# Selected keys projected with the compressed keys and values in the first loop, and the order of loads and products behind it

### What does this kernel compute?

```python
def hybrid_mixer(u, w_in, ...):                      # u: 1024 tokens x 1024, float32
    q_a, kc, vc, ks, vs, kw, vw, g_a, q_b, k_b, v_b, gate_a, gate_b = jnp.split(u @ w_in, split_offsets(), axis=-1)
    # nsa: compressed blocks (kc, vc through a two-layer MLP with gelu), selected blocks (ks, vs), window 512 (kw, vw)
    o_a = nsa_attention(q_a, kc, vc, ks, vs, kw, vw, g_a, ...)
    o_b = banded_attention(q_b, k_b, v_b, slopes, 128, sinks)
    merged = sigmoid(gate_a) * (o_a @ w_branch_a) + sigmoid(gate_b) * (o_b @ w_branch_b)
    return merged @ w_out
h = layer_norm(alpha * x + hybrid_mixer(x, ...), ln1_g, ln1_b)
out = layer_norm(alpha * h + square(relu(h @ w_up)) @ w_down, ln2_g, ln2_b)
```

### Which lines change?

The compressed keys' and values' weights and the selected keys' weights are packed into one array of 384 columns, loaded in five pieces into places of their own (`f_raw`, `f_hi`, `f_lo`), and the loop over landing tiles makes all three products. The units kv0 to kv3 and ks leave the ring, and kw moves ahead of cmp_w1. The window keys are projected right behind the values. PSUM banks, the idle products in the loop and the order of the splits are changed to fit.

```diff
-UNITS = ([(f"kv{i}", 2, 2 * P) for i in range(KT // 2)] + [("kb", KT, P)]
-         + [(f"q{i}", KT // 2, HALF) for i in range(4)] + [(f"v{i}", KT // 2, VALUE_COLS) for i in range(2)]
-         + [(f"cmp_w1_{i}", CT // 2, CMP_HIDDEN) for i in range(4)] + [("kw", KT, P), ("ks", KT, P)]
+
+
+FIRST_COLS = (COL_KC, COL_VC, COL_KS)
+FIRST = [(0, 1), (1, 2), (2, 4), (4, 6), (6, 8)]
+FIRST_OF = [i for i, (k0, k1) in enumerate(FIRST) for _ in range(k0, k1)]
+UNITS = ([("kb", KT, P)]
+         + [(f"q{i}", KT // 2, HALF) for i in range(4)] + [(f"v{i}", KT // 2, VALUE_COLS) for i in range(2)] + [("kw", KT, P)]
+         + [(f"cmp_w1_{i}", CT // 2, CMP_HIDDEN) for i in range(4)]
...
-INPUT_READ = U["ks"]
+INPUT_READ = U["kw"]
...
-RAW_RING = ([(3 + 8 * i, 0, LAST) for i in range(5)] + [(67, INPUT_READ + 6, LAST), (WINDOW_KEYS_AT, U["out0"], LAST)]
+RAW_RING = ([(3 + 8 * i, 0, LAST) for i in range(5)] + [(67, U["gate0"], LAST), (WINDOW_KEYS_AT, U["out0"], LAST)]
...
-            return {"scores": {"maxima": n if n == KV * R else n - 1, "piece": HIDDEN_PIECES, "ks_low": 4 * KV if first_slc else 0,
-                               "kw_low": n > KV * R, "cmp_low": u["kind"] == "wc"},
+            return {"scores": {"maxima": n - 1, "piece": HIDDEN_PIECES, "ks_low": 4 * KV if first_slc else 0,
+                               "kw_low": n >= KV * R, "cmp_low": u["kind"] == "wc"},
...
-        return {"project_kw": lambda: {"piece": HIDDEN_PIECES, **split(U["kw"], 1)},
-                "project_ks": lambda: {"project_kw": 1, **split(U["ks"], 1)},
+        return {"project_kw": lambda: {},
...
-                "ks_high": lambda: {"project_ks": n // (2 * KV) + 1},
+                "ks_high": lambda: {"project_kw": 1},
...
-                "kw_high": lambda: {"project_kw": 1}, "kw_low": lambda: {"kw_high": 1},
+                "kw_high": lambda: {"piece": HIDDEN_PIECES}, "kw_low": lambda: {"kw_high": 1},
...
-                "piece": lambda: {"project_ks": 2 * (gate >= 0), **split(PIECE_UNITS[n // 4], n % 4 // 2),
+                "piece": lambda: {"project_kw": 1, **split(PIECE_UNITS[n // 4], n % 4 // 2),
...
+    f_raw = sb("f_raw", 194, [P, KT, len(FIRST_COLS) * P])
+    f_lo = sb("f_lo", 194, [P, KT, len(FIRST_COLS) * P], F32R)
+    f_hi = sb("f_hi", 147, [P, KT, len(FIRST_COLS) * P], F32R)
...
-    KC_BANK, VC_BANK, KB_BANK, Q_BANK, HIDDEN_BANK = 0, 2, 4, (5, 6), 7
-    QT_BANK = {"swa": 4, "nsa": 7}
-    GT_BANK, CMP_BANK, KW_BANK, KS_BANK = 4, 4, 2, 5
+    KC_BANK, VC_BANK, KB_BANK, Q_BANK, HIDDEN_BANK = 0, 2, 4, (7, 4), 7
+    QT_BANK = {"swa": 7, "nsa": 4}
+    GT_BANK, CMP_BANK, KW_BANK, KS_BANK = 4, 4, 0, 5
...
-    VALUES = [((3,), 5), ((4,), 6), ((0, 1, 2), 1), ((5,), 2), ((6,), 0), ((7,), 1)]
+    VALUES = [((3,), 1), ((4,), 2), ((0, 1, 2), 3), ((5,), 0), ((6,), 1), ((7,), 2)]
...
-                load_unit(U["kv0"] + k // 2)
+            k0, k1 = FIRST[FIRST_OF[k]]
+            if k == k0 and cols.start == 0:
+                sp.dma_start(f_raw[:, k0:k1, :], first_weights[FIRST_OF[k]]).then_inc(f_loaded[FIRST_OF[k]], 16)
...
-                split(U["kv0"] + k // 2)
+            k0, k1 = FIRST[FIRST_OF[k]]
+            if k == k0 and cols.start == 0:
+                act.wait_ge(f_loaded[FIRST_OF[k]], 16)
+                act.activation(f_hi[:, k0:k1, :], f_raw[:, k0:k1, :], ACT.Copy).then_inc(f_hi_ready, 1)
...
-        split(U["cmp_w1_0"])
+        split(U["kw"])
...
+                act.wait_ge(unit_done, INPUT_READ + 1)
+                act.wait_ge(own_copied, 2)
                 keys_high("slc", KS_BANK + half, [copy], half)
             elif kind == "kw_high":
-                act.wait_ge(unit_done, U["kw"] + 1)
+                act.wait_ge(unit_done, U["cmp_w1_3"] + 1)
...
-        for name in ("q0", "q1", "q2", "q3"):
+        for name in ("q0", "q1", "q2"):
             split(U[name])
-        dve.wait_ge(unit_done, U["kb"])
+        dve.wait_ge(first_done, 1)
         blocks(0)
+        keys_low("swa", KB_BANK)
+        split(U["q3"])
         split(U["v0"])
-        keys_low("swa", KB_BANK)
         split(U["v1"])
         blocks(1)
         blocks_low(0)
-        split(U["cmp_w1_0"])
+        split(U["kw"])
...
-            n, t = U["kv0"] + k // 2, k % 2
             edges = [slice(c, c + HALF) for c in range(cols.start, cols.stop, HALF)]
-            for kind, bank in enumerate((KC_BANK, VC_BANK)):
-                columns = slice(kind * P, (kind + 1) * P)
-                outs = [ps[:, bank + c.start // HALF, :] for c in edges]
-
-                for hi_w, hi_x in ((True, True), (False, True), (True, False)):
-                    if kind == 0 and hi_x:
-                        if hi_w:
-                            pe.wait_ge(w_hi_ready, 2 * n + t + 1)
-                            pe.wait_ge(xh_ready, part + 1)
-                        else:
-                            weights_ready(n, t)
-                    elif kind == 0:
-                        pe.wait_ge(xl_ready, part + 1)
-                    for to, c in zip(outs, edges):
-                        done = pe.matmul(to, (hi_of if hi_w else lo_of)(n)[:, t, columns], (xh if hi_x else xl)[:, k, c],
-                                         start=k == 0 and hi_w and hi_x, stop=k == KT - 1 and not hi_x)
-            if t == 1:
-                done.then_inc(unit_done, 1)
+            for hi_w, hi_x in ((True, True), (False, True), (True, False)):
+                if hi_w and hi_x:
+                    pe.wait_ge(f_hi_ready, FIRST_OF[k] + 1)
+                    pe.wait_ge(xh_ready, part + 1)
+                elif hi_x:
+                    pe.wait_ge(f_lo_ready, FIRST_OF[k] + 1)
+                else:
+                    pe.wait_ge(xl_ready, part + 1)
+                for kind, bank in enumerate((KC_BANK, VC_BANK, KS_BANK)):
+                    for c in edges:
+                        done = pe.matmul(ps[:, bank + c.start // HALF, :], (f_hi if hi_w else f_lo)[:, k, kind * P:(kind + 1) * P],
+                                         (xh if hi_x else xl)[:, k, c], start=k == 0 and hi_w and hi_x,
+                                         stop=k == KT - 1 and not hi_x)
             if part < 2:
-                stay_warm(6)
+                stay_warm(4 - 2 * part)
+        done.then_inc(first_done, 1)
         project_keys(U["kb"], [ps[:, KB_BANK, 0:SWA_KEYS]], SWA0, SWA_KEYS).then_inc(unit_done, 1)
 
 
         for i in range(4):
             n = U["q0"] + i
+            if i == 2:
+                pe.wait_ge(k_lo_ready["swa"], 2 * KV)
             for t in range(KT // 2):
                 weights_ready(n, t)
                 k = (i % 2) * KT // 2 + t
@@ -1332,12 +1344,10 @@
         done.then_inc(vt_done, 1)
 
         for group, (blocks, bank) in enumerate(VALUES):
-            if group < 2:
-                pe.wait_ge(q_copied[group], 1)
-            elif group == TURNED_GROUP + 1:
+            if group == 1:
                 pe.wait_ge(cx_ready, 2 * 2 * KV)
-            elif group == TURNED_GROUP + 3:
-                pe.wait_ge(v_lo_ready, TURNED_GROUP + 1)
+            elif group > TURNED_GROUP + 1:
+                pe.wait_ge(v_lo_ready, group - TURNED_GROUP - 1)
             if group == TURNED_GROUP:
                 pe.wait_ge(vt_copied, 1)
                 for b in blocks:
@@ -1357,18 +1367,12 @@
             if b < KB - 1:
                 done.then_inc(v_done, 1)
             if group == 0:
-                pe.wait_ge(k_lo_ready["swa"], 2 * KV)
                 turn_queries("swa")
 
         def project_window_keys():
-            pe.wait_ge(v_lo_ready, TURNED_GROUP + 2)
+            pe.wait_ge(v_lo_ready, TURNED_GROUP + 3)
             project_keys(U["kw"], [ps[:, KW_BANK + half, 0:WIN_KEYS // 2] for half in range(2)], WIN0,
                          WIN_KEYS // 2).then_inc(unit_done, 1)
-
-        def project_selected_keys(half):
-            done = project_keys(U["ks"], [ps[:, KS_BANK + half, :]], half * HALF, HALF)
-            done.then_inc(unit_done if half else selected_half_done, 1)
-
 
         def turn_gelu():
             pe.wait_ge(gelu_ready, 1)
@@ -1398,8 +1402,6 @@
                 pe.wait_ge(gate_ready, 1)
             elif number == KV * R:
                 pe.wait_ge(k_lo_ready["slc"], 2 * 2 * KV)
-                pe.wait_ge(row_max, KV * R)
-            elif number == KV * R + 1:
```

More of the change, by code:

```diff
@@ L167 @@
 HIDDEN_PIECES = 4 * 4
-SPLIT0 = U["cmp_w1_1"]
+SPLIT0 = U["cmp_w1_0"]
 BESIDE = [(n, half) for n in SPLIT if SPLIT0 <= n < U["out0"] for half in range(2)]
@@ L182, in attention_order @@
     keys = [sum(n for _, _, n, _ in u["row"]) for u, _ in PARTS]
-    work = {"project_kw": [6.4], "project_ks": [5.2] * 2,
+    work = {"project_kw": [7.1],
             "scores": [0.08 * (len(u["row"]) - 1) + 2 * (n + 64 * (len(u["row"]) - 1)) / 2400 for (u, _), n in zip(PARTS, keys)], "maxima": [0.1 * len(u["row"]) + n / 960 for (u, _), n in zip(PARTS, keys)],
@@ L196, in attention_order @@
             "branch_b": [0.64] * HEADS, "branch_a": [0.64] * FIRST_A}
```

(53 more changed lines are left out.)

### Where does the old version spend its time?

How to read it: one execution, slowest core, us unless ns; L and a number is a source line. 1 busy time by engine, 2 the same in 40 slices (tenths; PEclk the granted TensorE clock), 3 DMA queues, 4 the chain that set the end, 5 groups by cost and what they waited for, 6 DMA issues and landing times.

```text
span 308.5 us, 4306 instructions; the slowest of 8 cores (304.7 to 308.5 us)
## 1 busy us (share of the span) xinstructions
PE 291.9 (95%) x1556; PEld 241.3 (78%) x1556; DVE 249.3 (81%) x373; ACT 211.0 (68%) x329; POOL 45.7 (15%) x55
## 2 busy tenths in 40 slices
PE   7799996999999999999999999999999999999991
PEld 3388884999998887688877786658788888888890
DVE  2379669996986879999997992977989889889486
ACT  3466477365777598989799962616979779779430
POOL 4003000036011510893362000000000000000000
PEclk9799999999999999999999999999999999999997
DMA  7999599124594068403937999999999999996001
GB/s 140 301 347 274 202 302 322 63 68 141 191 342 146 0 226 320 139 0 138 283 125 254 293 314 339 337 333 339 338 338 312 308 337 335 345 320 276 0 0 68
DMA packets 14949, 71.37 MB, mean 231 GB/s; under 512 B 1424, under 2 KB 1696, under 8 KB 8528
## 3 DMA queue, kind: packets, MB, share of 16 engines
q1 hardware_dynamic: 14624, 70.36, 68.7%
q0 software_dynamic: 304, 0.74, 1.0%
HBM read 70.57 MB, written 0.52 MB: 230 GB/s over the span
## 4 chain that ended last, share of the span: by engine, by line
PE 70%; DVE 18%; DMA 5%; ACT 3%; issue 2%; POOL 1%; SPq 0%; DVEq 0%; ACTq 0%
PE ps L1251 45%; PE ps L1299 7%; DVE w_lo L956 5%; PE ps L1586 4%; PE ps L1452 3%; DVE cx_raw L992 3%; PE ps L1439 3%; DMA x_raw<-x_t 3%; PE ps L1424 2%; ACT w_hi L725 2%; DMA w_raw<-w_q 2%; DVE pt_lo L1098 2%; DVE p_wc L1082 2%; DVE cx_lo L998 1%; PE ps L1617 1%
## 5 line engine op out<-in xcount | busy, mean ns | idle before, releaser
L956 DVE TENSOR_TENSOR w_lo<-w_raw,w_hi 128x1024 fp32r<-128x1024 f32 (+3 forms) x122 | 134.6, 1149 | 21.0 <-ACT w_hi L725 20.3
L725 ACT ACTIVATE w_hi<-w_raw 128x1024 fp32r<-128x1024 f32 (+3 forms) x122 | 113.0, 981 | 12.8 <-DMA w_raw<-w_q 8.0
L1251 PE MATMUL ps<-w_hi,turned_hi 128*128 128x512 f32 x64 | 26.0, 405 | 0.7 <-DVE turned_lo L1204 0.7
L1251 PE MATMUL ps<-w_hi,turned_lo 128*128 128x512 f32 x64 | 25.1, 392 | 0.0
L1251 PE MATMUL ps<-w_lo,turned_hi 128*128 128x512 f32 x64 | 25.0, 391 | 0.0
L1098 DVE TENSOR_TENSOR pt_lo<-ps,pt_hi 128x512 fp32r<-128x512 f32 (+1 forms) x32 | 21.2, 684 | 2.8 <-ACT pt_hi L825 2.6
L1251 PE MATMUL ps<-w_hi,u_hi 128*128 128x256 f32 (+1 forms) x96 | 21.7, 321 | 0.5 <-DVE u_lo L1222 0.5
L1251 PE MATMUL ps<-w_lo,u_hi 128*128 128x256 f32 (+1 forms) x96 | 21.5, 320 | 0.0
L1251 PE MATMUL ps<-w_hi,u_lo 128*128 128x256 f32 (+1 forms) x96 | 21.5, 319 | 0.0
L825 ACT ACTIVATE pt_hi<-ps 128x512 fp32r<-128x512 f32 (+1 forms) x32 | 18.1, 595 | 1.9 <-PE ps L1439 1.7
L1251 PE MATMUL ps<-w_hi,xh 128*128 128x256 f32 (+3 forms) x56 | 18.8, 335 | 0.1
(11 more groups left out here) (191 smaller groups left out, 651.5 us busy)
## 6 DMA issues: line engine op xcount, KB each, us to landing
w_raw<-w_up SPq DMA_DIRECT2D x16, 1024.0 KB, 18.2
w_raw<-w_down SPq DMA_DIRECT2D x16, 1024.0 KB, 20.6
w_raw<-w_gate SPq DMA_DIRECT2D x8, 1024.0 KB, 7.1
w_raw<-w_q SPq DMA_DIRECT2D x4, 1024.0 KB, 6.3
w_raw<-w_cmp_w SPq DMA_DIRECT2D x4, 1024.0 KB, 8.2
w_raw<-w_branch SPq DMA_DIRECT2D x4, 1024.0 KB, 5.4
w_raw<-w_out SPq DMA_DIRECT2D x4, 1024.0 KB, 14.0
x_raw<-x_t SPq DMA_DIRECT2D x7, 512.0 KB, 12.4
```

What stands on the lines that cost most here:

```text
L725: act.activation(hi_of(n)[:, tiles], unit(w_raw, RAW_SLOT, n)[:, tiles], ACT.Copy).then_inc(w_hi_ready, 1)
L956: dve.tensor_tensor(lo_of(n)[:, tiles], unit(w_raw, RAW_SLOT, n)[:, tiles], hi_of(n)[:, tiles], ALU.subtract).then_inc(w_lo_ready, 1)
L1251: done = pe.matmul(to, stat, moving[columns], start=first and n == 0, stop=last and n == 2)
```

### What were the times without the change?

| what | value |
|---|---|
| time before, median of 3 | 310.27 us (310.22 to 310.82) |
| profiled execution, its own time | 310.27 us |
| its span, slowest core (all cores 304.7 to 308.5) | 308.5 us |
| TensorE (PE) busy | 291.9 us, 95% |
| TensorE weight loads (PEld) busy | 241.3 us, 78% |
| VectorE (DVE) busy | 249.3 us, 81% |
| ScalarE (ACT) busy | 211.0 us, 68% |
| DMA moved | 71.37 MB, mean 231 GB/s |

### What happened to the run time?

Run time went up by 3.5%.

| | before | after |
|---|---|---|
| time, median | 310.28 us | 321.67 us |
| ratio of after to before | | 1.0353, 95% interval 1.0325 to 1.038 |
| profiled execution: time, span of its slowest core | 310.27, 308.5 us | 322.33, 320.5 us |
| TensorE busy | 291.9 us (95%) | 297.3 us (93%) |
| VectorE busy | 249.3 us | 248.4 us |

The kernel became 3.5% slower, some 11 us.

The account below looks back on a forecast made before the run. TensorE was taken as the bound where the change acts, except for late value-weight parts and a nearly full VectorE in the attention. Sum: 310.3 - 4 + 1 = 307.3 us, between 304.0 and 311.5.

Parts of the forecast that it names:

- The loop grows by some 10 us and ends near 44 us: Loop over token tiles: takes in the selected keys' 48 products (11.0 us), ending some 10 us later, near 44 us.
- The 2.9 us of waits for the value weights vanish, and six idle products go: TensorE is 4 us ahead: Loop to values: 2.9 us of waits and 1.6 us of idle products go, 0.5 us is lost; about 4 us gained.
- One of the 4 us is given back, since the attention starts later but the selected keys' copies come earlier: Attention: sliding part and gelu start about 13 us later, earlier copies fill part of VectorE's 3 us idle; 1 us lost.
- The MLP shifts as a whole: MLP behind the attention: should shift as a whole, with no term of its own in the sum.
- The way to the other side: Attention: VectorE bounds it all, TensorE gets new gaps of 6 us or so; 312 us, chance of slower 0.23.

### Why was the prediction wrong?

The prediction was 307.3 us, 3 us faster, and the kernel became 11 us slower. The main cause of the 11 us is that the selected keys' products (the keys of the attention over selected blocks, 11 us of TensorE) were worth more where they stood, at the entry of the attention, than in the first loop. Between 86 and 122 us TensorE idles 8.5 us instead of 0.2 us, and the granted clock there falls to a mean of 0.81. Before the change, 18 us of window-key and selected-key products (7.0, 5.5 and 5.5 us) ran there, while ScalarE and VectorE made the gelu, the first softmax rows and most of the keys' high and low parts. This work of ScalarE and VectorE did not move with the products: the parts of the selected keys go into the place of the tokens, so ScalarE began them at 86.4 us, behind the last window-key product, 44 us after the products themselves. The closest test leaves the selected keys in the first loop, puts the window keys and the gate loads back as they were, and takes 316.5 us: 7.5 us slower than the kernel before in spite of the faster start, with 10.6 us of the chain of waits almost wholly in the keys' parts.

The prediction's steps, one by one:

- **The loop grows by some 10 us and ends near 44 us.** It ended at 42.3 us, without a gap from 13.5 us on. Right, and a little better: 3.3 us ahead by then, where the prediction had 1.1. It took off half a microsecond because the second part has nine products instead of six, at 0.48 us each. The nine took 2.1 us in all, at a granted clock of 1.00; the six had taken 2.7 us in a stretch with a mean of 0.79.
- **The 2.9 us of waits for the value weights vanish, and six idle products go: TensorE is 4 us ahead.** It was more. At 86.4 us it had done 18.0 us of keys, where before at 86.7 us it had done 11.8 us of hidden products: 6.2 us more work, 0.3 us earlier. The mechanism was right, and the size too small.
- **One of the 4 us is given back, since the attention starts later but the selected keys' copies come earlier.** This step failed. I treated the moved products as work that can stand anywhere, and looked only at whether VectorE has room for the copies. The question was what TensorE does meanwhile. From 86 us to the merged rows 15.5 us were lost: 6.5 us ahead became 9.0 us behind. Idle time at the entry makes 8.3 us of it, idle time later 1.2 us, and the clock about 4.6 us; 1.4 us stay open. The sliding attention and the gelu started 17.7 us later, not 13 us as forecast.
- **The clock.** The prediction did not price it. A product of 512 columns starts every 0.227 us at a granted clock of 1.00 and every 0.43 us behind a gap (of 2.5 us, in the kernel with the selected keys' parts put behind the splits), the two levels of 2.4 and 1.2 GHz. With unread products in the two gaps 48 hidden products took 6.04 instead of 8.56 us. From the start of the selected keys' parts to the merged rows it then took 103.8 instead of 108.4 us. The Trainium skill, "TensorE: Matmul & The Clock Gate", section "Wait — 56ns, not 53.3ns?", gives 215.7 ns and 426.7 ns between starts at these two levels; the trace agrees within 12 ns.
- **The order of ScalarE's and VectorE's steps.** 5.7 us of selected-key low parts stood ahead of a weight split that TensorE needed next. Moving them behind it brought the kernel to 316.0 us, 4.6 us better by the ratios. This overlaps with the clock, since the same gap makes both. In the Trainium skill the table at the head of "TensorE: Matmul & The Clock Gate" calls the queues of ScalarE and VectorE strictly first-in, first-out. That is how the trace reads: the split starts 0.04 us after the last of these parts. Moving the window-key parts behind the gelu won nothing (322.2 us): the wait went from the gelu to a row maximum.
- **The MLP shifts as a whole.** Wrong by 3 us. The gate products moved back, the ring's places came free later, and the up weights landed at 209 us with VectorE's splits of them ahead of the layer norm. With 2 MB less to load ahead of them the norm followed the merged rows by 14.3 us again, as before the change, instead of 17.6 us, and the kernel took 318.4 us.
- **The way to the other side.** It named new gaps of TensorE where the 11 us of selected keys had stood, of 6 us, and a time of 312 us. The kind was right, with 8.3 us more idle time at the entry. It left out the clock behind such gaps and the late loads, so its time was too low by 10 us.

The three losses overlap and do not add up to a return. With the selected-key parts reordered, unread products in the gaps and half of the output weights' loads the kernel took 314.7 us, still 5.3 us over the kernel before. TensorE there had 2.8 us of idle time and 5.2 us of unread products at the entry. That these 8 us are the missing cover is read from the traces and from the test with the window keys back in place. Two kernels that would settle it were not tried: one that gives TensorE other useful work there, and one that gives the selected keys' parts a place of their own, so that ScalarE and VectorE could make them before 86 us.

### What carries over to other kernels?

Before work of the busiest engine is moved to close a gap, look at what the other engines do beside it: products that need nothing new are cover for a chain of ScalarE and VectorE, and the 18 us here hid one that showed as two gaps once they had gone. Ask too whether the steps that read the moved results can move with them, or wait for a place. Price a new gap with the slower clock behind it, here 8.3 us of idle time and some 4.6 us of clock. And follow what the moved work releases: ring places, and with them the loads of a later stage, moved back by 15 to 21 us (the loads of the branch weights).

### What did the runs show of the hardware that was not expected?

A gap of 3.9 us on TensorE was followed by 48 products of 256 columns of which the first 26 started every 0.213 us and the last 21 every 0.119 us. With 14 products of no use inside the gap, which left a wait of 0.6 us there, all 48 ran at the faster pace, and the granted clock stayed at 1.00 to 122 us. The waits ahead of the keys' parts were the same in both kernels (2.7 us on ScalarE, 3.3 and 0.7 us on VectorE), so the gain was the clock's. In the MLP of the kernel before, 60 products took 11.11 to 11.13 us beside loads at a DMA share of 0.97 to 1.00 (309 to 340 GB/s), and 30 took 5.58 us once the loads had ended, 0.186 us each: the loads did not slow them.
